# The first head's value projection moved between the turns of x, and the sample's two parts in one stationary tile

## The diff under test

The values of head 0 get their weights (groups 6 and 7) first, between the second and the third x tile in the load queue. TensorE projects the values of a prompt tile when its turned x has been split, between the turns of the later tiles, and the sample's values after the last turn; the gate columns come behind that. One remainder of these weights is taken on VectorE between the x tiles, the other on GpSimd. The sample's 32 high and 32 low rows are copied side by side into one tile `xs`: one matmul with the high weights gives high*high in rows 0 to 31 and low*high in rows 32 to 63 of PSUM, a second adds high*low to the first rows; that is 16 matmuls where there were 24 with 128 stationary columns. The rows 32 to 63 are evicted apart and added on VectorE before the RG-LRU, in all heads. The loads of head 0's groups are put in another order: 6, 7, then 0 and 3, and 1, 2, 4, 5, 8, 9 as slots come free. The diff, without memory layout and constants:

```diff
...
@@ -103,7 +103,7 @@
     RS = NGR // 2
 
 
-    PJ_A0, PJ_B0, PJ_LOOP, PJ_HEAD = 2, 6, 16, 14
+    PJ_A0, PJ_B0, PJ_LOOP, PJ_HEAD = 2, 4, 14, 14
     PART_B = (4, 5, 6, 7, 10, 11)
     MS_HEAD, MS_PRE = 16, 14
     MS_COLS = 12
...
@@ -183,7 +183,8 @@
         w_slots = at("w", 2 * RS, KT, P, mem=rounded)
         hl_values = [w_slots[:, 2 + a:6 + a:2] for a in range(2)]
         xh, xl = parts("xh", KT, N)
-        xflat = [at("xh", KT * N + P - LS, plus=m * KT * N, mem=rounded) for m in range(2)]
+        xs = at("xs", KT, 2 * LS, mem=rounded)
+        v_low = at("sel", HD)[0:LS]
         lru_y, m_y = source("LRU_Y", "lru", KT, N), source("M_Y", "my", KT, N)
         Mb, En = at("mb", H, N), at("en", H, N)
         both_rows = at("mb", 2 * H * N)
...
@@ -452,14 +452,24 @@
 
         def use_of(hd, g):
 
+            if isinstance(hd, int) and hd == 0 and 4 <= g < 8:
+                return (6, 7, 0, 0)[g - 4]
             return part_a(hd) + g if g < 4 else part_b(hd) + PART_B[g - 4] - 4
 
+        FIRST = [6, 7, None, 0, 1, 2, 3, 4, 5, 8, 9]
+
+        def weight(hd, g):
+
+            return FIRST.index(g) if isinstance(hd, int) and hd == 0 and g < NGR else hd * NGR + (1 + g)
+
         def group_used(hd, g):
 
             return use_of(hd, 7 if g == 6 else g) + 1
 
         def landed(hd, g):
 
+            if isinstance(hd, int) and hd == 0 and g % RS in (1, 2):
+                return 16 if g >= RS else 32
             return hd * 32 + 16 * (g // RS + 1 + 2 * (g % RS == RS - 1))
 
         def mix_landed(n, m):
@@ -500,6 +510,9 @@
             for j in range(J):
                 src = x_prompt[0, tok(j), :] if j < JP else x_sample[0]
                 sp.dma_start(x_in[0:rows_of[j], j, :], src).then_inc(x_in_landed[j], 16)
+                if j == 1:
+                    for g in (6, 7):
+                        group(ds(GROUPS[g], P), g % RS)
 
             for dst, r0, src in (
                 (v1, V1C["cw"], conv_w[0].rearrange("t (c p) -> (t c) p", p=P)),
...
@@ -566,12 +579,12 @@
             for m in range(NE - 2, TILES):
                 sp.dma_start(y_dram[m * P:(m + 1) * P, :], zeros).then_inc(rows_zeroed, 16)
             sp.dma_start(y_dram[TILES * P:TILES * P + 1, :], zeros[0:1]).then_inc(rows_zeroed, 16)
-            sp.wait_ge(pj_full, PJ_A0)
-            load_group(0, RS - 1, wait=False)
-            for g in range(RS, NGR):
-                load_group(0, g)
-            for g in range(RS - 2):
-                load_group(1, g)
+            for g, done in ((1, 1), (2, 1), (4, PJ_A0), (5, group_used(0, 0)), (8, group_used(0, 3)), (9, group_used(0, 4))):
+                sp.wait_ge(pj_full, done)
+                load_group(0, g, wait=False)
+            for g, before in ((0, 5), (1, 1), (2, 2)):
+                sp.wait_ge(pj_full, group_used(0, before))
+                load_group(1, g, wait=False)
 
             def head_loads(hd, ahead):
                 for g in range(RS - 2, NGR):
...
@@ -755,10 +763,15 @@
                     pool.affine_select(out=d, in_=d, compare_op=ALU.is_ge, fill=0.0, base=0,
                                        pattern=[[1, rows_of[j]]], channel_multiplier=-1).then_inc(masked, 1)
 
+            low_group(0, 6)
+            pool.wait_ge(x_split, 2 * J)
+            for m, x in enumerate((xh, xl)):
+                const(pool.tensor_copy(xs[:, :, m * LS:(m + 1) * LS], x[:, :, LP:N].bitcast(F32)))
+
             pool.wait_ge(rows_scanned, 1)
             for m, dst in enumerate((p_m, s_m)):
                 pool.dma_start(dst[0, 0].rearrange("(h a) -> h a", a=1), mout[:, m:m + 1]).then_inc(small_out, 16)
-            pool.wait_ge(lo_done, 1 + 8)
+            pool.wait_ge(lo_done, weight(0, 8))
             for g in range(8, 13):
                 low_group(0, g)
             masks(0)
@@ -893,13 +906,14 @@
                 act.copy(hl[slot][0], raw[slot]).then_inc(hi_done, 1)
 
             x_roots(range(0, 1))
-            x_roots(range(1, 3))
+            x_roots(range(1, 2))
 
             def high_group(hd, g):
 
                 high(g % RS, landed(hd + g // NGR, g % NGR) if g >= NGR else landed(hd, g))
 
             act.wait_ge(consts, NCONST)
+            high_group(0, 6)
 
             for j in range(J):
                 n = rows_of[j]
@@ -909,11 +923,13 @@
                     act.copy(xh[:, 4 * half:4 * half + 4, tok(j)], MS[:, half, :].rearrange("p (m n) -> p m n", m=4)[:, :, 0:n])\
                         .then_inc(xh_ready, 1)
                 if j == 0:
+                    high_group(0, 7)
+                    x_roots(range(2, 3))
+                if j == 1:
                     x_roots(range(3, J))
-                if j == 1:
+                if j == 3:
                     high(RS - 1, 32)
-                if j == 3:
-                    high_group(0, 0)
+            high_group(0, 0)
 
             lam = v1t[:, V1C["lam"]:V1C["lam"] + KT]
             act.wait_ge(v_turned, 1)
@@ -921,6 +937,13 @@
             st.link(act.activation(ltmp, ltmp, ACT.Exp, scale=-1.0))
             act.activation(ltmp, ltmp, ACT.Ln, bias=ones[:, 0:1]).then_inc(lam_log, 1)
 
+            def emptied(ins):
+                ins.then_inc(pj_free, 1)
+
+            act.wait_ge(pj_full, 1)
+            act.copy(v[:, 0:JP, :].rearrange("p j n -> p (j n)"), PJ[:, 0:2, :].rearrange("p a n -> p (a n)"))
+            act.copy(v[0:LS, JP, :], NM[0:LS, 0, 0:HD])
+            emptied(act.copy(v_low, NM[LS:2 * LS, 0, 0:HD]))
             act.wait_ge(small_in, 48)
             high_group(0, 1)
             act.wait_ge(pj_full, PJ_A0)
...
@@ -981,16 +1001,22 @@
 
             def second_part(hd, inputs=(4, 5)):
 
-                for t in inputs:
+                for t in inputs[:-1]:
                     to_conv(hd, t)
-                high_group(hd, 8)
-                high_group(hd, 9)
-                bank(use_of(hd, 6))
-                if not (isinstance(hd, int) and hd == 0):
+                if isinstance(hd, int) and hd == 0:
+                    high_group(hd, 8)
+                    to_conv(hd, inputs[-1])
+                    high_group(hd, 9)
+                else:
+                    to_conv(hd, inputs[-1])
+                    high_group(hd, 8)
+                    high_group(hd, 9)
+                    bank(use_of(hd, 6))
                     act.wait_ge(head_out, hd * 64 + 64)
-                emptied(act.copy(v[:, 0:JP, :].rearrange("p j n -> p (j n)"), pj(0).rearrange("p a n -> p (a n)")))
-                bank(use_of(hd, 7))
-                emptied(act.copy(v[0:LS, JP, :], pj(1)[0:LS, 0, 0:HD]))
+                    emptied(act.copy(v[:, 0:JP, :].rearrange("p j n -> p (j n)"), pj(0).rearrange("p a n -> p (a n)")))
+                    bank(use_of(hd, 7))
+                    act.copy(v[0:LS, JP, :], pj(1)[0:LS, 0, 0:HD])
+                    emptied(act.copy(v_low, pj(1)[LS:2 * LS, 0, 0:HD]))
 
                 if isinstance(hd, int) and hd == 0:
                     for s in range(2):
...
@@ -1298,9 +1323,43 @@
                     for m in range(4):
                         last = pe.transpose(b[:, P * m:P * m + n], x_in[0:n, j, ds((4 * half + m) * P, P)], ident[0:n, 0:n])
                     filled(last)
+
+            def prompt_values(j):
+
+                out = pj(0)[:, j // 2, (j % 2) * HD:(j % 2 + 1) * HD]
+                for kt in range(KT):
+                    last = three_passes(pe, out, lambda a: (xh, xl)[a][:, kt, tok(j)],
+                                        lambda a: hl_values[a][:, :, kt, :], kt == 0, kt == KT - 1)
+                return last
+
+            def sample_values(out):
+                for kt in range(KT):
+                    if kt == 0:
+                        pe.matmul(out[0:2 * LS], xs[:, kt, :], hl_values[0][:, :, kt, :], start=True, stop=False)
+                    last = pe.matmul(out[0:LS], xs[:, kt, 0:LS], hl_values[1][:, :, kt, :], start=False, stop=False)
+                    if kt:
+                        last = pe.matmul(out[0:2 * LS], xs[:, kt, :], hl_values[0][:, :, kt, :], start=False, stop=kt == KT - 1)
+                return last
+
+            def first_values(j):
+                pe.wait_ge(x_split, 2 * j + 2)
+                prompt_values(j)
+
+            turn_x(0)
+            turn_x(1)
+            pe.wait_ge(lo_done, 2)
+            first_values(0)
+            turn_x(2)
+            first_values(1)
+            turn_x(3)
+            first_values(2)
+            turn_x(4)
+            first_values(3)
             pe.wait_ge(vec_in, 160)
             filled(pe.transpose(ms_use(2 * J)[:, 0:P], v1, ident))
             filled(pe.transpose(ms_use(2 * J + 1)[:, 0:V2R], v2[0:V2R], ident[0:V2R, 0:V2R]))
+            pe.wait_ge(consts, NCONST + 2)
+            sample_values(NM[:, 0, 0:HD]).then_inc(pj_full, 1)
             pe.wait_ge(x_split, 2 * J)
 
             def columns(b, slot, w, x, signal, parts_ready=()):
@@ -1319,33 +1378,30 @@
                 u = use_of(hd, g)
```

(77 more changed lines are left out.)

## The computation

```
xn = rmsnorm(x, g_mix)
z  = xn @ w_in                  # per head: q, k, lru input (2 x 128 columns each), v (256), o (256); gates; g_a, g_b
q, k, lru input -> causal convolution over 4 tokens; q, k -> silu
lru_y = RG-LRU(conv(lru input)) # block matmuls for two gates, then a scan over tokens
m_y   = mLSTM(q, k, v, input and forget gates, old state) * sigmoid(o)
x = x + (sigmoid(g_a) * (lru_y @ w_pa) + sigmoid(g_b) * (m_y @ w_pb)) @ w_out
x = x + moe(rmsnorm(x, g_ffn))  # 16 experts in 4 groups, top 1 group, top 2 experts
y = rmsnorm(x, g_final)         # and the new conv, lru and mLSTM states
```

## Baseline

| | |
|---|---|
| time, median of 3 runs | 1011.85 us (1010.19 to 1013.21) |
| profiled execution, span | 1010.4 us |
| PE busy | 964.9 us (95%) |
| PE weight load busy | 849.7 us (84%) |
| DVE busy | 671.7 us (66%) |
| ACT busy | 550.9 us (55%) |
| chain that ended last: PE, of it L490 | 73%, 61% |
| chain that ended last: DVE | 13% |

### Its profile

One profiled execution on the slowest core, in us unless ns is written; L12 is line 12 of the kernel. 1 busy time (PEld: TensorE's weight loads), 2 busy tenths in 40 slices (PEclk: granted clock), 3 DMA queues, 4 the chain that ended last, 5 costly groups with the idle time before them and its releaser, 6 DMA issues.

```text
span 1010.4 us, 16760 instructions
## 1 busy us (share of the span) xinstructions
PE 964.9 (95%) x5977; PEld 849.7 (84%) x5977; DVE 671.7 (66%) x865; ACT 550.9 (55%) x616; POOL 268.2 (27%) x184
## 2 busy tenths in 40 slices
PE   5999899999999999899999999999899999999986
PEld 3999789889978987899999987777788888888874
DVE  5496669759867965711111115389999899898976
ACT  5645534826453482343333224366777787877753
POOL 1014214323422332243443344014201101010162
PEclk9999999999999999899999999999999999999998
DMA  8552131314223222232233268469999999999977
GB/s 285 199 176 64 48 116 53 102 28 143 64 55 116 55 69 71 63 88 83 83 85 97 88 196 302 179 232 342 381 413 414 412 415 413 414 414 414 412 200 194
DMA packets 148840, 201.56 MB, mean 199 GB/s; under 512 B 14664, under 2 KB 91870, under 8 KB 148676
## 3 DMA queue, kind: packets, MB, share of 16 engines
q1 hardware_dynamic: 140586, 173.66, 49.4%
q0 software_dynamic: 4656, 16.21, 5.3%
q10 hardware_dynamic: 3562, 11.23, 2.9%
HBM read 177.11 MB, written 23.97 MB: 199 GB/s over the span
## 4 chain that ended last, share of the span: by engine, by line
PE 73%; DVE 13%; issue 5%; ACT 3%; DMA 2%; POOL 2%; DVEq 1%; POOLq 0%; ACTq 0%; SPq 0%
PE PJ L490 61%; DVE MEM L1864 2%; PE NM L1420 2%; DVE MEM_R L2134 2%; POOL MEM L869 2%; PE PJ L1356 2%; PE MS L1389 1%; DVE MEM L1964 1%; PE MS L1627 1%; DMA MEM<-expert_rows,MEM 1%; PE NM L1562 1%; PE MS L1412 1%; DMA MEM<-in_x_prompt_dram 1%; DVE MEM_R L2050 1%; DVE M_Y L1971 1%
## 5 line engine op out<-in xcount | busy, mean ns | idle before, releaser
L490 PE MATMUL PJ<-MEM_R 128*128 128x272 f32 (+2 forms) x5016 | 802.0, 320 | 11.4 <-DVE MEM_R L2260 2.7
L490 PEld LDWEIGHTS PJ<-MEM_R 128*128 128x128 f32 x5016 | 720.8, 190 | 74.3 <-issue 9.0
L745 POOL TENSOR_TENSOR MEM_R<-RAW,MEM_R 128x1024 fp32r<-128x1024 f32 x72 | 178.5, 2487 | 343.0 <-ACT MEM_R L893 343.0
L2134 DVE TENSOR_TENSOR MEM_R<-CHUNK,MEM_R 128x2048 fp32r<-128x2048 f32 x100 | 225.0, 2289 | 15.8 <-ACT MEM_R L1161 14.5
L1161 ACT CAST MEM_R<-CHUNK 128x2048 fp32r<-128x2048 f32 x100 | 189.4, 1913 | 18.6 <-PE PJ L490 7.1
L893 ACT CAST MEM_R<-RAW 128x1024 fp32r<-128x1024 f32 x81 | 84.2, 1048 | 123.2 <-DMA RAW<-in_w_pb_dram 42.3
L2034 DVE TENSOR_TENSOR MERGED<-PJ,MEM 128x544 f32<-128x544 f32 x14 | 10.1, 725 | 132.4 <-PE PJ L490 132.4
L825 POOL COPY MEM<-MEM 128x1 uint32 (+1 forms) x16 | 20.3, 1270 | 226.6 <-PE MS L1627 226.6
L1864 DVE SCALAR_TENSOR_TENSOR MEM<-MEM 128x548 f32<-128x548 f32 x72 | 58.9, 818 | 8.5 <-DVE MEM L1864 0.9
L955 ACT COPY MEM<-PJ 128x272 f32<-128x272 f32 x24 | 9.1, 377 | 41.3 <-PE PJ L490 41.3
L1179 ACT CAST MEM_R<-MS 128x1024 fp32r<-128x1024 f32 x17 | 17.3, 1016 | 24.4 <-PE MS L1627 24.4
(11 more groups left out here) (341 smaller groups left out, 937.4 us busy)
## 6 DMA issues: line engine op xcount, KB each, us to landing
CHUNK<-in_w_gate_dram SPq DMA_DIRECT2D x34, 1024.0 KB, 8.5
CHUNK<-in_w_up_dram SPq DMA_DIRECT2D x34, 1024.0 KB, 10.0
CHUNK<-in_w_down_dram SPq DMA_DIRECT2D x34, 1024.0 KB, 9.1
RAW<-in_w_in_dram SPq DMA_DIRECT2D x56, 512.0 KB, 3.7
expert_rows<-MEM ACTq DMA_DIRECT2D x15, 512.0 KB, 6.0
expert_rows<-MEM SPq DMA_DIRECT2D x10, 512.0 KB
kept_rows<-MEM SPq DMA_DIRECT2D x4, 1024.0 KB
RAW<-in_w_pa_dram SPq DMA_DIRECT2D x8, 512.0 KB, 3.6
```

The costliest lines, as they stand in the source:

```text
L490: ins = pe.matmul(out, w(a), x(b), start=first and n == 0, stop=last and n == 2)
L745: tt(lo, raw[slot], hi.bitcast(F32), ALU.subtract).then_inc(lo_done, 1)
L2134: tt(moe_hl[c][1], moe_raw[c], moe_hl[c][0].bitcast(F32), ALU.subtract).then_inc(chunk_lo[c], 1)
```

## Timing with the edit

Run time stayed within half a per cent, up by 0.35%.

The changed kernel takes 1014.97 us, median of 20 runs (1009.98 to 1019.85), against 1011.84 us before (20 runs): a ratio of 1.0035 with a 95% interval of 1.0019 to 1.005, so it is slower by about 3 us, where some 10 us faster was forecast. The profiled executions spanned 1011.5 and 1010.4 us, so they show only 1.1 us of this.

The account below looks back on a forecast made before the run. TensorE was taken to bound this part from 26.45 us on; 8.5 us from head 0 plus 2 from heads 1 to 3 gave 10.5 us gained, so 1001.5 us, range 996.5 to 1008.

Parts of the forecast that it names:

- 8.5 from head 0: Head 0: value matmuls leave TensorE's full stretch, so lru gates start near 77.5 us instead of 86.05, 8.5 us gained.
- Turning x and projecting values together, at low and full pace: Head 0's start: values from about 13.5 us, first tile some 5 us instead of 2.9, turns and values ending near 33.
- The feared case, a low pace throughout: Head 0's turns and values: values about 24 us instead of 12, late gates, about 1013 us; slower had chance 0.04.
- The wait of head 0's lru gates for the convolution of the first lru input (group 4): After groups 0 to 5: lru gates wait for group 4's convolution, no longer covered by values, priced at 1 to 2 us.
- Eight matmuls fewer in heads 1 to 3: Heads 1 to 3: 8 matmuls fewer each at 0.12 us, at most 2.9 us, of which 2 counted.

## Afterwards

### Why the prediction was wrong

The prediction said 10.5 us faster: 8.5 from head 0, where the value matmuls leave a full stretch of TensorE, and 2 from eight matmuls fewer in each later head. The kernel became 3 us slower.

**The main cause: the change moved the buffers of the expert weights in SBUF off a multiple of 256 bytes, and the transfers of the expert stage became slower.** This is the step that failed: the prediction took it, without saying so, that the expert stage near the end, whose instructions do not change, keeps its time, and it put the cost of the new memory layout at nothing. The new tile of 512 words stands where 96 words of padding stood, so the buffers that begin at byte 127488 before begin at 129152 after. In the expert stage, where the DMA engines are full in both kernels (share 1.04), 398 to 399 GB/s are moved instead of 414; from about 880 us on a tile takes 18.4 us instead of 17.8, and between 700 and 960 us ScalarE's casts wait 33.4 us for weights instead of 4.4. At the stage's end TensorE waits 5.68 us instead of 2.66 for the last weights, and with the granted clock then at 0.52 its next 60 matmuls take 16.45 us instead of 13.92. Put alone into the kernel before, the shift costs 7.3 us (1020.05 against 1012.77). Taken out of the changed kernel, it gives back 7.65 (1006.79 against 1014.44). A gap of 128 bytes ahead of these buffers, which puts them on a multiple of 256 again, gives back as much (1007.37, 0.9944 of before). The gap also moves tiles behind these buffers, so it is not shown that the weights' buffers alone make up the loss. So the schedule of the change is a gain of 5.6 us by its ratio (0.9945, 0.9928 to 0.9962), and the layout more than eats it.

The Trainium skill, "DMA: Bandwidth & Descriptors", section "How a descriptor splits into AXI transactions", says that a descriptor which does not start on a 256-byte boundary begins with a transaction from the boundary below, and that the bytes before its start still cost beats. By the page's table an estimate for a line of 2048 bytes, begun 128 bytes late, is 68 beats for 64, 6% more, and for the 4096-byte lines of w_down 132 for 128, 3% more. The direction agrees with the trace; its rate falls by 3.7% (414 to 398.5). The page words it for reads, while here the destination is off the boundary; no run here shows the transactions themselves.

**Turning x and projecting values together, at low and full pace: right, and better than said.** The values were expected from 13.5 us and came at 12.90; the gate columns were expected to start near 33 and started at 30.84. The first value tile took 4.61 us at the low pace, the next 3.10. The feared case, a low pace throughout, did not come.

**The wait of head 0's lru gates for the convolution of the first lru input (group 4): mis-sized.** The term was 1 to 2 us and measured 6.76. Without the values in between, TensorE reaches the lru gates just when VectorE runs that convolution, and GpSimd takes the remainders of the weight groups 8 and 9 at the same time: three steps of two tensors from SBUF took 6.68 us instead of 2.44. In the wait the granted clock fell, to 0.54 in the window of 80 to 85 us, and the 8 matmuls behind it took 3.93 us instead of 2.12. That left 3.6 us of lead at the first scores where 8.5 were forecast. With the old addresses, and the remainders held back until the convolution had ended, the wait was 1.12 us instead of 5.70 and the kernel 3.5 us faster (1003.29 against 1006.79); it then was 9.5 us under the kernel before (1012.77), close to the forecast, though in part by the granted clock told of below. The kernel before already showed the effect: one convolution took 4.45 us for its three steps beside GpSimd, but the values hid it.

The Trainium skill, "SBUF — State Buffer", section "Who interferes with whom", says that a VectorE instruction with two SBUF inputs contends with a GpSimd instruction that reads SBUF; the trace agrees, with 6.68 against 2.44 us for the same three steps.

**Eight matmuls fewer in heads 1 to 3: the removal was right, the gain hardly came.** The forecast counted 2 us of at most 2.9, allowing for some of this wait. From the scores of the second pass to those of the third the loop took 87.33 us after (194.05 to 281.38) against 87.28 before (199.17 to 286.45). The lru gates at 258.80 us now wait 1.29 us for the convolution, where a wait of 0.27 is found before: the time that the matmuls freed was spent waiting for VectorE.

**What the prediction did not count, and what is luck in the lead.** The lead in the profiled executions still grew from 3.6 us at head 0's scores to 6.9 at the start of the expert stage. Some 3 us of that are granted clock behind two waits that are equal in both: 16 score matmuls took 4.98 us before and 3.34 after, and 30 matmuls near 415 us took 5.55 and 4.03. At the first place the granted clock fell in both profiles with the old schedule and in none of five with the new; why is not shown. At the second it fell in two of those five too, so that half of the 3 us is luck.

### What to carry to other kernels

When a change resizes a tile, look at the address of every buffer behind it that a transfer-bound stage fills: a change of layout can cost a stage far from the edit more than the edit gains, and two runs, the old schedule with the new addresses and the new schedule with the old ones, tell the two apart. A filler taken out of a full engine's stretch uncovers the chain that it hid, so price that chain by its durations beside the engines that will run then, not by its quiet ones. A wait also costs the matmuls behind it when the granted clock falls in it, so a lead read from one execution can hold some microseconds of clock.

### What the runs showed of the hardware

- In the expert stage 413 to 414 GB/s were moved with weight buffers that begin on a multiple of 256 bytes (127488 and 129280) and 398 to 399 with a start 128 bytes past one (129152), at the same DMA share of 1.04; no other offset was run. The share of busy engines does not show this; the rate does.
- Three convolution steps on VectorE took 2.44 us without GpSimd beside them and 6.68 us beside two GpSimd subtractions of 2.34 us each.
- With TensorE busy with turns and values from 12.90 us on, 24 value matmuls went from 4.61 to 3.10 us between the first and the second tile, and 8 turns from 1.94 to 1.03 us, while the windows of the first 30 us granted 1.00 at both paces; the granted clock of the rows did not show this low pace.
- The same wait cost the granted clock in some executions and not in others. Behind waits of 2.33 to 2.36 us near 415 us, the same 30 matmuls took 5.54 to 5.56 us in four profiled kernels and 4.02 to 4.04 in three. Behind the four waits of 5.70 to 6.76 us for head 0's convolution the 8 matmuls took 3.81 to 4.02 us, against 2.12 without such a wait.
